# Building a gate matrix by indirect accumulating DMAs in place of one-hot products

**Trace summary.** How to read it: one execution, slowest core, us unless ns; L and a number is a source line. 1 busy time by engine, 2 the same in 40 slices (tenths; PEclk the granted TensorE clock), 3 DMA queues, 4 the chain that set the end, 5 groups by cost and what they waited for, 6 DMA issues and landing times.

```text
span 4949.7 us, 72201 instructions
## 1 busy us (share of the span) xinstructions
PE 4758.6 (96%) x27894; PEld 4199.0 (85%) x27894; DVE 2859.1 (58%) x7037; ACT 1623.0 (33%) x2560; POOL 1220.1 (25%) x773
## 2 busy tenths in 40 slices
PE   7899899999999999999978989999999999999998
PEld 4875499999999988888858755999999999888887
DVE  3864318865555247777647652188655551577776
ACT  2252223334444322222223522233344443222222
POOL 0000003332222357322100000033322223673221
PEclk9977899999999999999989779999999999999999
DMA  4104203333443488888641052133334443888885
GB/s 188 45 1 138 119 35 121 120 122 130 165 165 147 157 283 292 305 292 292 216 155 45 1 167 89 52 114 124 118 139 156 164 164 144 303 291 304 292 297 199
DMA packets 306624, 823.06 MB, mean 166 GB/s; under 512 B 32358, under 2 KB 133254, under 8 KB 298374
## 3 DMA queue, kind: packets, MB, share of 16 engines
q1 hardware_dynamic: 222216, 535.54, 31.2%
q0 software_dynamic: 45056, 134.38, 7.9%
q10 hardware_dynamic: 39168, 151.01, 7.9%
HBM read 655.67 MB, written 165.15 MB: 166 GB/s over the span
## 4 chain that ended last, share of the span: by engine, by line
PE 91%; DVE 3%; DMA 3%; ACT 1%; DVEq 1%; issue 1%; SPq 0%; POOL 0%; ACTq 0%
PE sbank L517 12%; PE sbank L516 12%; PE sbank L518 12%; PE sbank L932 5%; PE sbank L935 5%; PE sbank L938 5%; PE vbank L932 5%; PE vbank L935 5%; PE vbank L938 5%; PE sbank L913 5%; PE vbank L834 3%; DVE AR L978 2%; PE sbank L853 1%; PE vbank L658 1%; PE sbank L856 1%; PE sbank L857 1%
## 5 line engine op out<-in xcount | busy, mean ns | idle before, releaser
L1910 POOL TENSOR_TENSOR UL<-AR,UH 128x1024 fp32r<-128x1024 f32 x256 | 626.6, 2448 | 2911.8 <-ACT UH L1662 2911.8
L516 PE MATMUL sbank<-HTH,UH 128*128 128x320 f32 x4096 | 1273.2, 311 | 15.1 <-POOL UL L1910 15.1
L517 PE MATMUL sbank<-HTL,UH 128*128 128x320 f32 x4096 | 1267.4, 309 | 0.0
L518 PE MATMUL sbank<-HTH,UL 128*128 128x320 f32 x4096 | 1267.2, 309 | 0.0
L516 PEld LDWEIGHTS sbank<-HTH,UH 128*128 128x128 f32 x4096 | 770.9, 188 | 15.5 <-issue 15.5
L517 PEld LDWEIGHTS sbank<-HTL,UH 128*128 128x128 f32 x4096 | 770.7, 188 | 0.0
L518 PEld LDWEIGHTS sbank<-HTH,UL 128*128 128x128 f32 x4096 | 770.4, 188 | 0.0
L1565 DVE TENSOR_SCALAR AR<-CON,AR 128x128 f32<-128x128 f32 x1024 | 321.8, 314 | 569.3 <-PE sbank L913 569.0
L1672 ACT ACTIVATE AR<-sbank 128x320 f32<-128x320 f32 x512 | 224.3, 438 | 1160.3 <-PE sbank L518 1160.2
L1872 ACT ACTIVATE VH<-AR 128x1024 fp32r<-128x1024 f32 x256 | 271.1, 1060 | 962.2 <-PE vbank L938 961.4
L1904 POOL DMA_INDIRECT AR<-in_v,AR x256 | 343.6, 1342 | 666.8 <-DVE AR L1458 627.5
(11 more groups left out here) (247 smaller groups left out, 7187.7 us busy)
## 6 DMA issues: line engine op xcount, KB each, us to landing
AR<-in_u SPq DMA_DIRECT2D x256, 512.0 KB, 3.2
AR<-in_v SPq DMA_DIRECT2D x256, 512.0 KB, 4.4
hidden<-AR ACTq DMA_DIRECT2D x256, 320.0 KB, 2.2
gates<-AR ACTq DMA_DIRECT2D x16, 4096.0 KB, 12.4
AR<-gates SPq DMA_DIRECT2D x64, 1024.0 KB, 8.7
AR<-hidden SPq DMA_DIRECT2D x256, 256.0 KB, 6.9
AR<-in_w_ada SPq DMA_DIRECT2D x32, 1024.0 KB
AR<-in_w_in SPq DMA_DIRECT2D x14, 1472.0 KB, 6.2
```

What stands on the lines that cost most here:

```text
L516: pe.matmul(ps, UH[:, b, k, :], HTH[:, k, cols], start=(k == 0), stop=False)
L517: pe.matmul(ps, UH[:, b, k, :], HTL[:, k, cols], start=False, stop=False)
L518: ins = pe.matmul(ps, UL[:, b, k, :], HTH[:, k, cols], start=False, stop=(k == KD - 1))
L1910: g.tensor_tensor(UL[:, b % 2, :, :], UR[b % 2], UH[:, b % 2, :, :].bitcast(F32), ALU.subtract)\
```

**Old kernel.**

| | before |
|---|---|
| time, median of 3 runs | 4916.78 us (4916.4 to 4919.6) |
| span of the profiled execution | 4949.7 us |
| PE busy | 4758.6 us (96%) |
| DVE busy | 2859.1 us (58%) |
| ACT busy | 1623.0 us (33%) |
| POOL busy | 1220.1 us (25%) |
| bytes moved by DMA | 823.06 MB, mean 166 GB/s, highest slice 305 GB/s |

**Computes.**

```python
def peer_ffn(x, wq, subkeys, U, V):
    ...
    top_s, pos = lax.top_k(cand, PEER_TOPK)
    eidx = jnp.take_along_axis(cidx, pos, axis=-1)
    g = jax.nn.softmax(top_s, axis=-1)
    ...
    def blk(args):
        xi, ei, gi = args
        act = jnp.einsum('tkd,td->tk', U[ei], xi)
        hw = jax.nn.gelu(act, approximate=False) * gi
        return jnp.einsum('tk,tkd->td', hw, V[ei])
```

**Change tried.** VectorE turns the picks of tiles 1 to 4 into element numbers of the gate matrix in HBM, which now lies block by block, with 512 tokens in a row. Sixteen plain DMAs a layer clear it while the mixer runs. GpSimd then issues 512 indirect DMAs a layer, each of which adds one gate for each of 128 tokens to the memory. An add of the next head waits until those of the head before have landed, for each tile. Three adds follow each of the blocks 12 to 51; the rest follow block 51. From block 52 on VectorE makes the low halves of U. The prompt tile is picked last. The first four blocks of V are loaded before the gates are complete.

```diff
-PICK_BLOCKS = (20, 10, 10, 10)
-OH_BLOCKS = 64
+TILE_ORDER = (1, 2, 3, 4, 0)
+SPLIT_POOL = 52
+ADDS_FROM, ADDS_PER_BLOCK = 12, 3
...
@@ TensorE
-                for t in range(1, NT):
-                    hidden_loop(PICK_BLOCKS[t - 1])
-                    pk_t.next(pe)
-                    ps = V.open(pe)
-                    pe.transpose(ps[:, 0:P], sel[0], ident)
-                    pe.transpose(ps[:, P:2 * P], sel[1], ident)
-                    V.close(pe.transpose(ps[:, 2 * P:3 * P], gate.rearrange("p h k -> p (h k)"), ident))
-                turns = OH_BLOCKS // 4
-                with pe.Fori(0, turns) as j:
...
-                        for b in range(4):
-                            oh_t.next(pe)
-                            ps = S.open(pe)
-                            for q in range(4):
-                                ins = pe.matmul(ps[:, q * P:(q + 1) * P], OH[:, b, q, 1, :], OH[:, b, q, 0, :],
-                                                start=True, stop=True)
-                            S.close(ins)
...
+                hidden_loop(NK)
@@ VectorE
-                for t in range(NT):
+                for t in TILE_ORDER:
...
+                        v.tensor_scalar(pabf[0], sel[1], float(ND), place, ALU.mult, ALU.add)
+                        v.drain()
+                        v.scalar_tensor_tensor(pabf[1], sel[0], float(P * ND), pabf[0], ALU.mult, ALU.add)
+                        v.drain()
+                        v.tensor_scalar(pabf[0], pabf[1], float((t - 1) * P), 1.0, ALU.add, ALU.subtract)
+                        v.drain()
+                        v.tensor_copy(slot_of[t - 1], pabf[0])
...
-                for k in range(ND // 4):
...
-                    for q in range(4):
-                        tok = 4 * k + q
-                        v.tensor_scalar(OH[:, k % 4, q, 1, :], iota, IGT[1][:, tok:tok + 1], None, ALU.is_equal)
-                        ins = v.tensor_scalar(OH[:, k % 4, q, 0, :], iota, IGT[0][:, tok:tok + 1], IGT[2][:, tok:tok + 1],
-                                              ALU.is_equal, ALU.mult)
-                    ins.then_inc(onehot_ready, 1)
+                v.wait_ge(u_split, NK * layer + SPLIT_POOL)
+                for b in range(SPLIT_POOL, NK):
+                    v.wait_ge(u_high, NK * layer + b + 1)
+                    tt(UL[:, b % 2, :, :], UR[b % 2], UH[:, b % 2, :, :].bitcast(F32), ALU.subtract).then_inc(u_split, 1)
@@ GpSimd
+                def gate_add(n):
+                    if n < P:
+                        i, h, k = 0, n // TOPK, n % TOPK
+                    else:
+                        m = (n - P) // TOPK
+                        i, h, k = 1 + m % 3, m // 3, n % TOPK
+                    if k == 0:
+                        if h == 0:
+                            g.wait_ge(picks_ready, 4 * layer + i + 1)
+                        else:
+                            g.wait_ge(gates_added[i], 16 * (P * layer + TOPK * h))
+                    c = TOPK * h + k
+                    g.indirect_dma_start(gates_flat.rearrange("(x o) -> x o", o=1),
+                                         bass.IndirectOffsetOnAxis(ap=slot_of[i][:, c:c + 1], axis=0),
+                                         gate_of[i][:, c:c + 1], None, compute_op=ALU.add).then_inc(gates_added[i], 16)
...
-                for b in range(NK):
+                for b in range(SPLIT_POOL):
                     uh.next(g)
                     g.tensor_tensor(UL[:, b % 2, :, :], UR[b % 2], UH[:, b % 2, :, :].bitcast(F32), ALU.subtract)\
                         .then_inc(u_split, 1)
+                    if b == ADDS_FROM:
+                        g.wait_ge(gates_cleared_in, 16 * 16 * (layer + 1))
+                    if b >= ADDS_FROM:
+                        for _ in range(ADDS_PER_BLOCK):
+                            gate_add(added)
+                            added += 1
+                for n in range(added, 4 * P):
+                    gate_add(n)
@@ SyncE
+                sp.wait_ge(zero_ready, layer + 1)
+                for c in range(16):
+                    sp.dma_start(gates_cleared[:, c], zero.unsqueeze(1).broadcast_to([P, 8, ZERO]))\
+                        .then_inc(gates_cleared_in, 16)
                 sp.wait_ge(phase_done, 3 * (ph + 2))
...
-                for slot in range(2):
-                    sp.wait_ge(gates_stored[slot], 16 * (layer + 1) * (ND // GT) // 2)
+                sp.wait_ge(experts_ready, layer + 1)
+                for b in range(4):
+                    sp.dma_start(VR[:, b, :], io["v"][layer, b]).then_inc(v_in[b], 16)
+                for i in range(4):
+                    sp.wait_ge(gates_added[i], 16 * P * (layer + 1))
```

More of the change, by code:

```diff
@@ L64 @@
 GROUP = 4
-PICK_BLOCKS = (20, 10, 10, 10)
-OH_BLOCKS = 64
+TILE_ORDER = (1, 2, 3, 4, 0)
 EXP_AFTER = (8, 17, 26, 35, 44)
+SPLIT_POOL = 52
+ADDS_FROM, ADDS_PER_BLOCK = 12, 3
+ZERO = 512
 NV = 4
@@ L81 @@
 A_UR, A_UH, A_UL, A_GE = 19736, 21784, 23832, 25880
-A_GS = (28440, 36632)
+A_ZERO = A_MIX - ZERO
 A_PICK = 1536
@@ L257, in hybrid_step @@
         den = small(8).rearrange("p (k h) -> p k h", k=2)
+        place = small(1)
         ident = CON[:, C_ID:C_ID + P]
@@ L331, in hybrid_step @@
         SUBT = ROWS[:, 0:2048].rearrange("p (c k) -> p c k", c=HC)
-        IGT = [ROWS[:, i * ND:(i + 1) * ND] for i in range(3)]
+        gate_of = [ROWS[:, i * P:(i + 1) * P] for i in range(4)]
+        slot_of = [ROWS[:, (4 + i) * P:(5 + i) * P].bitcast(U32) for i in range(4)]
+        zero = AR[:, A_ZERO:A_ZERO + ZERO]
         eidx, hidx = (ROWS[:, A_PICK + i * P:A_PICK + (i + 1) * P].bitcast(U32) for i in range(2))
@@ L354, in hybrid_step @@
         GE = AR[:, A_GE:A_GE + 2 * N].rearrange("p (s n) -> p s n", s=2)
-        OH = AR[:, A_X:A_X + 4096].rearrange("p (s t k n) -> p s t k n", s=4, t=4, k=2)
-        GS = [AR[:, a:a + NK * GT].rearrange("p (b t) -> p b t", b=NK) for a in A_GS]
         VR = AR[:, A_VR:A_VR + 4 * D].rearrange("p (s c) -> p s c", s=4)
@@ L362, in hybrid_step @@
         GG = [AR[:, A_GG + i * GROUP * ND:A_GG + (i + 1) * GROUP * ND]
-              .rearrange("p (h b t) -> p h b t", h=ND // GT, b=GROUP) for i in range(2)]
+              .rearrange("p (b t) -> p b t", b=GROUP) for i in range(2)]
+        gates_flat = io["gates"].rearrange("h p b t -> (h p b t)")
+        gates = gates_flat[0:NK * P * ND].rearrange("(b p t) -> b p t", p=P, t=ND)
+        gates_cleared = gates_flat[0:NK * P * ND].rearrange("(p c r z) -> p c r z", p=P, c=16, z=ZERO)
         VH, VL = rounded("VH", [4, D], A_VH), rounded("VL", [4, D], A_VL)
@@ L414, in hybrid_step @@
         picks_ready = sem("picks_ready")
-        onehot_ready = sem("onehot_ready")
-        gates_stored = [sem(f"gates_stored{i}") for i in range(2)]
+        zero_ready = sem("zero_ready")
+        gates_cleared_in = sem("gates_cleared_in")
+        gates_added = [sem(f"gates_added{i}") for i in range(4)]
         experts_ready = sem("experts_ready")
@@ L503, in _ @@
             wi_t, ws_i, it_t = [Tally(x, by=16) for x in wi_in], Tally(wi_split), Tally(it_split)
-            mix_t, pk_t, oh_t, low_t = Tally(mix_ready), Tally(picks_ready), Tally(onehot_ready), Tally(low_ready)
+            mix_t, low_t = Tally(mix_ready), Tally(low_ready)
             us_t, vs_t, sp_t = Tally(u_split), Tally(v_split), Tally(split_ready)
@@ L888, in _ @@
                 barrier()
-                for t in range(1, NT):
-                    hidden_loop(PICK_BLOCKS[t - 1])
-                    pk_t.next(pe)
-                    ps = V.open(pe)
-                    pe.transpose(ps[:, 0:P], sel[0], ident)
-                    pe.transpose(ps[:, P:2 * P], sel[1], ident)
-                    V.close(pe.transpose(ps[:, 2 * P:3 * P], gate.rearrange("p h k -> p (h k)"), ident))
-                turns = OH_BLOCKS // 4
-                loop_base["gate", layer] = S.filled.n
-                with pe.Fori(0, turns) as j:
[L903 to L908, removed]
-                        for b in range(4):
-                            oh_t.next(pe)
-                            ps = S.open(pe)
-                            for q in range(4):
-                                ins = pe.matmul(ps[:, q * P:(q + 1) * P], OH[:, b, q, 1, :], OH[:, b, q, 0, :],
-                                                start=True, stop=True)
-                            S.close(ins)
-                    for x in (S.filled, us_t, oh_t):
-                        x.leave(turns)
-                hidden_loop(NK - sum(PICK_BLOCKS) - OH_BLOCKS)
+                hidden_loop(NK)
                 loop_base["hidden", layer] = S.filled.n
@@ L1001, in _ @@
             v.tensor_reduce(sel32, ident.rearrange("p (j c) -> p c j", c=32), AX_X, ALU.add).then_inc(sel_ready, 1)
+            v.tensor_reduce(place, CON[:, C_TRIB:C_TRIB + P], AX_X, ALU.add)
             for layer in range(DEPTH):
@@ L1500, in _ @@
                             v.drain()
-                    if t > 1:
-                        copy_picks(t - 1)
```

(42 more changed lines are left out.)

**Forecast.** The prediction took TensorE to bound the hidden stage: 4917 us less 239 for the one-hot products, plus 10 for stalls, plus about 10 for the clearing and the value stage's changed start, gave 4698 us, range 4670 to 4830 us.

**Outcome.** Run time went up by 6.9%.

The changed kernel takes 5279.5 us (median of 4 runs, 5267.2 to 5286.2), the one before 4918.2 us in the same comparison: 1.069 times as long, with a 95% interval of 1.065 to 1.073. It is slower by about 360 us, where some 220 us less had been forecast. The runs of the kernel before spread from 4916.4 to 4965.7 us here; its profiled execution of 4949.7 us (granted clock 0.959) lies within that spread, so nothing shows that recording makes an execution longer. The profiled execution of the changed kernel, 5284.4 us, is that of a timed run of 5286.2 us.

What follows compares the result with a forecast made beforehand.

Steps and rivals of the forecast that it cites:

- TensorE bounds the hidden stage at 7.04 us a block: Hidden stage: TensorE's matmuls follow without a gap, 7.04 us for each of a layer's 128 hidden blocks.
- removing the one-hot products is worth 239 us: TensorE: one-hot products removed, 119.4 us busy in the first layer, all on the path, about 239 us in two layers.
- Clearing 33.5 MB fits in SyncE's gap: Gate clearing: 33.5 MB fits in 110 us at 305 GB/s, within the 153.7 us in which SyncE issues nothing.
- The 10 us set aside for the clearing and the start of the value stage: Clearing and the changed start of the value stage: about 10 us added to the kernel time.
- An add costs what a 4-byte gather costs, 0.94 us and 0.30 us: GpSimd: each of 512 adds a layer priced from the nearest instruction, the gather, 0.94 us plus a 0.30 us gap.
- Three adds and a subtraction fit in a block: Hidden stage up to block 52: GpSimd's three adds and one subtraction take 6.2 us of a block's 7.04 us.
- 5 us a layer for the adds that must wait until earlier ones have landed: GpSimd: every sixteenth add waits about 4.6 us from the earlier add's issue; charged 5 us a layer.
- The other 392 adds end inside the 535 us of the remaining blocks: After block 52: 392 adds take 486 us, 76 blocks last 535 us, so adds just end before the value stage.
- VectorE is idle there, so its low halves cost nothing: After block 52: the low halves that VectorE takes over are short and VectorE is idle then; nothing charged.
- the forecast's own sum: Whole kernel: 4917 less 239, plus 10 for stalls, plus about 10 for clearing and value-stage start, gives 4698 us.
- The strongest way to a slower kernel, an add far dearer than a gather: GpSimd adds: at 2.2 us each the kernel takes about 5490 us, at 1.6 us some 4880; slower given 0.10.

**Why the prediction was wrong.**

The forecast was 4698 us, and 5279.5 us were measured. The main cause: an indirect DMA that accumulates costs GpSimd at least 1.54 us plus 0.30 us, where the forecast had 0.94 us plus 0.30 us, and there are 512 of them a layer in one queue. GpSimd, which had been idle for two thirds of the hidden stage, became the engine that ends it. With the same DMAs as plain writes, whose instruction takes 0.96 us, the kernel took 4770.0 us in place of 5279.5 us; with no adds at all 4695.1 us.

The prices in two stretches of the changed kernel's layer one are read from GpSimd's groups, 850 to 1130 us (three adds after each block) and 1150 to 1600 us (nearly only adds):

```profile
L1852 POOL DMA_INDIRECT gates<-AR x97 | 168.8, 1740 | 33.4 <-issue 23.8 <-DMA gates<-AR 9.6
```

```profile
L1852 POOL DMA_INDIRECT gates<-AR x231 | 372.7, 1613 | 77.3 <-issue 73.7 <-DMA gates<-AR 3.6
```

Point by point:

- **TensorE bounds the hidden stage at 7.04 us a block, and removing the one-hot products is worth 239 us: right.** With no adds the stage lasts 901.7 us in layer one, against 1017.6 us before. The kernel is then 223 us faster than the 4918.2 us of the kernel before, or 237 us faster than the 4932.4 us that it took beside this run.
- **Clearing 33.5 MB fits in SyncE's gap: right, and at no cost that shows.** The sixteen DMAs are issued in 78 us and the next issue comes 149 us after their start, about as much as before. The 10 us set aside for the clearing and the start of the value stage are too small to be told from the 50 us by which runs of the kernel before differ.
- **An add costs what a 4-byte gather costs, 0.94 us and 0.30 us: wrong, and this step failed.** The add is 1.55 us with nothing else running, 1.85 us from one to the next. The price came from a row of the gather in the kernel before: the right engine, the right row size and the right number of rows, but another operation. Written plainly, the same DMAs keep to it (0.96 us); the accumulate adds 0.59 us to each. With the rows of each add halved to 64 it still takes 1.40 us and the kernel 5126.4 us, so most of the add's price is fixed, whatever the rows.
- **Three adds and a subtraction fit in a block: wrong as a consequence.** Around 40 blocks of layer one the adds come every (168.8 + 33.4) / 97 = 2.09 us, waits and slow ones included. 2.45 + 3 x 2.09 = 8.7 us is 1.7 us over the 7.04 us of a block, 66 us in 40 blocks. The hidden stage is 969.4 - 901.7 = 68 us longer than without adds. The forecast had charged 5 us a layer for the adds that must wait until earlier ones have landed; these waits alone took 13 us a layer (26.5 us in ten).
- **The other 392 adds end inside the 535 us of the remaining blocks: wrong.** They come every (372.7 + 77.3) / 231 = 1.95 us and take 764 us, 229 us too long. TensorE waits 220 us and 225 us before the value stage's first product. The forecast had 486 us for them: 278 us too little, of which the 49 us of slack that it saw took up the first part.
- **VectorE is idle there, so its low halves cost nothing: true for VectorE, not for GpSimd.** A DMA that GpSimd starts during a two-input subtraction of VectorE takes longer, until that has ended: 1.68 us and not 0.96 us as a plain write, 2.28 and not 1.55 us as an add. As a plain write it comes every 1.41 us on average, which makes 392 x 1.41 = 552 us, and even that kernel waits some 21 us a layer. Two-input instructions of the picks hold up adds in the blocks before as well, where the price is 2.09 us. At 1.85 us for every add the forecast's own sum would give about 5135 us (392 of them end 190 us late, and 40 blocks last 0.96 us longer); the 145 us from there to 5279.5 us are these delays and the waits for landing. The Trainium skill, in "SBUF — State Buffer", section "Who interferes with whom", has VectorE's instructions with two inputs in SBUF contend with GpSimd instructions that read SBUF. The trace agrees: the subtraction reads two arrays in SBUF, the indirect DMA has its row numbers there, and the overlap costs 0.73 us. That reading these row numbers is what waits is not shown.
- **The strongest way to a slower kernel, an add far dearer than a gather, was named rightly and given too little chance.** At 2.2 us an add it was to end near 5490 us. The average price was 1.95 to 2.09 us and the time 5279.5 us. The range up to 4830 us rested on a price that no row of an add showed, and the forecast's sum showed how steep the way is on that side: from 1.24 us on, each tenth of a microsecond an add costs up to 100 us.

With the measured prices the sum closes: 4695 us with no adds, 2 x 66 us in the blocks and 2 x 229 us behind them give 5285 us, against 5279.5 us.

What the adds didn't do: their traffic didn't slow TensorE. With 256 adds a layer both waits of the value stage were gone although half of the packets remained, and from 1200 to 1600 us of the changed kernel TensorE was busy without a gap while GpSimd issued one add after the other. And TensorE's granted clock, which falls to 0.50, the lower of its two levels (1.2 and 2.4 GHz), while the engine is idle (the window of 1715 to 1925 us of the changed kernel, whose columns are busy us of each engine, then granted clock, DMA share and GB/s), costs nothing that can be seen in the value stage behind it:

```profile
1715.00:1925.00 210.00, 0.00 (x0) 0.00 (x0) 0.02 (x1) 0.00 (x0) 174.69 (x116) 0.50 0.24 9
```

From the first value product of layer two to the end of the span it is 5284.4 - 4569.8 = 714.6 us after such a wait, and 4949.7 - 4235.4 = 714.3 us in the kernel before, after a wait of 4.7 us. In the blocks with three adds the short waits do lower the clock (0.93 from 1000 to 1100 us). TensorE's waits inside layer one's hidden stage are 47 of the 68 us that it grew; the rest is slower products. GpSimd sets the pace there, so at the full clock TensorE would have waited longer instead; that is argued and not shown.

That the adds can't be handed to another engine is cited, not shown: in the Trainium skill, "DMA: Bandwidth & Descriptors", section "SWDGE vs HWDGE vs iDMA", accumulating during a DMA is for GpSimd alone. No run here tried another engine.

**What to carry to other kernels.**

When work moves from the engine that bounds the kernel to an idle one, the idle time is the budget, and it is spent at the new instruction's own price times its count. Take that price from a row of the same operation; where there is none, give the range the factor that a neighbouring operation could be off by. Here 0.94 us became 1.55 us, and at the first price 486 of 535 us were already spent, so little was left to absorb it. And check the helper that frees the engine: VectorE took the subtractions, and slowed the very queue that it was to relieve, by 0.73 us in a block where it saved GpSimd 2.4 us.

**What the runs showed of the hardware.**

- An indirect DMA of 128 rows of 4 bytes takes GpSimd 0.94 us as a gather and 0.96 us as a scatter, but 1.55 us with an add; with 64 rows the add takes 1.40 us. About 0.30 us lie between one and the next.
- The same DMA becomes 32 packets as a plain scatter and 144 with an add, 80 with an add of 64 rows: one a row and 16 more. The add lands 3.0 us after its issue and the plain scatter 2.3 us (medians). The gather's 4.6 us is no fair comparison, since the gathers run in the value stage, whose other DMAs are busier.
- Sixteen DMAs that read the same cleared 2 KB of each SBUF partition over and over moved 380 GB/s (the last column), together with the little else that ran; the first 60 us of the kernel before, its loads at the start, had 336 GB/s in the same view.

```profile
240.00:300.00 60.00, 56.88 (x272) 38.28 (x271) 36.74 (x173) 32.34 (x106) 0.00 (x0) 0.63 1.03 380
```

- An indirect DMA that GpSimd starts during a two-input instruction of VectorE ends only 0.83 us (plain scatter) or 1.41 to 1.43 us (add) after that instruction. The delay was 0.73 us beside a subtraction of 1.23 us and, in one case, 1.47 us beside an instruction of 2.29 us.
